# A two-layer hybrid block: w_o by token block, the router chain reordered, five gates of layer 2 as split products, an expert's last transposes inside its fifth down products

**Profile.** One profiled execution on the slowest core, in us unless ns is written; L12 is line 12 of the kernel. 1 busy time (PEld: TensorE's weight loads), 2 busy tenths in 40 slices (PEclk: granted clock), 3 DMA queues, 4 the chain that ended last, 5 costly groups with the idle time before them and its releaser, 6 DMA issues.

```text
span 1722.7 us, 23738 instructions
## 1 busy us (share of the span) xinstructions
PE 1669.3 (97%) x8895; PEld 1417.0 (82%) x8895; DVE 1338.8 (78%) x1217; ACT 990.1 (57%) x866; POOL 299.9 (17%) x395
## 2 busy tenths in 40 slices
PE   8999899999999999999999999999999999999994
PEld 8887879999888788788888888888888888888883
DVE  4778774454566877698888888898898888898895
ACT  4224334443321443577777777777777777776772
POOL 7817510890400751000000000000000000000000
PEclk9999999999999898899999999999999999999997
DMA  8431375555444136599899899999999999998990
GB/s 277 146 124 56 123 239 191 182 187 174 136 125 140 60 123 216 197 372 377 316 367 378 318 364 359 341 357 357 348 363 348 354 368 326 371 368 326 355 377 36
DMA packets 224705, 454.10 MB, mean 264 GB/s; under 512 B 7323, under 2 KB 69837, under 8 KB 224637
## 3 DMA queue, kind: packets, MB, share of 16 engines
q1 hardware_dynamic: 223024, 448.33, 73.1%
q0 software_dynamic: 1504, 4.82, 1.0%
q10 hardware_dynamic: 108, 0.03, 0.0%
HBM read 452.09 MB, written 1.05 MB: 263 GB/s over the span
## 4 chain that ended last, share of the span: by engine, by line
PE 87%; DVE 4%; POOL 3%; issue 2%; ACT 2%; DMA 0%; DVEq 0%; POOLq 0%; SPq 0%; ACTq 0%
PE bank L1027 80%; PE bank L1463 2%; PE bank L1530 1%; ACT split L801 1%; PE bank L1107 1%; PE bank L1251 1%; PE bank L1261 1%; DVE y_l L1971 1%; PE bank L1549 1%; PE bank L1550 0%; PE bank L1114 0%; POOL ys L743 0%; POOL stat L656 0%; DVE h_t L1623 0%; DVE stat L1613 0%
## 5 line engine op out<-in xcount | busy, mean ns | idle before, releaser
L1609 DVE TENSOR_TENSOR split<-raw,split 128x2048 fp32r<-128x2048 f32 x336 | 768.5, 2291 | 111.2 <-ACT split L801 106.8
L801 ACT ACTIVATE split<-raw 128x2048 fp32r<-128x2048 f32 x336 | 645.2, 1923 | 198.9 <-PE bank L1027 198.9
L1027 PE MATMUL bank<-split,xe_h 128*128 128x512 f32 x1792 | 576.0, 393 | 1.1 <-DVE xe_l L1936 1.1
L1027 PEld LDWEIGHTS bank<-split,xe_h 128*128 128x128 f32 x1792 | 337.2, 188 | 72.7 <-DVE split L1609 2.0
L1027 PE MATMUL bank<-split,xe_l 128*128 128x512 f32 x896 | 349.5, 390 | 0.0
L1027 PE MATMUL bank<-split,et_h 128*128 128x512 f32 x896 | 286.7, 391 | 3.2 <-DVE et_l L1957 2.1
L655 POOL TENSOR_SCALAR stat<-stat 128x1 f32<-128x1 f32 (+1 forms) x10 | 1.9, 194 | 1161.8 <-DVE stat L1617 1157.1
L1027 PEld LDWEIGHTS bank<-split,et_h 128*128 128x128 f32 x896 | 169.1, 189 | 38.9 <-DVE et_l L1957 2.3
L1027 PEld LDWEIGHTS bank<-split,xe_l 128*128 128x128 f32 x896 | 168.9, 188 | 33.6
L1027 PE MATMUL bank<-split,et_l 128*128 128x512 f32 x448 | 175.1, 391 | 0.0
L1601 DVE TENSOR_TENSOR split<-raw,split 128x2048 fp32r<-128x2048 f32 x33 | 79.2, 2402 | 80.8 <-ACT split L793 80.7
(11 more groups left out here) (407 smaller groups left out, 2274.9 us busy)
## 6 DMA issues: line engine op xcount, KB each, us to landing
raw<-in_moe_w_gate_dram SPq DMA_DIRECT2D x112, 1024.0 KB, 5.6
raw<-in_moe_w_up_dram SPq DMA_DIRECT2D x112, 1024.0 KB, 6.2
raw<-in_moe_w_down_dram SPq DMA_DIRECT2D x112, 1024.0 KB, 5.6
raw<-in_w_in_dram SPq DMA_DIRECT2D x36, 1024.0 KB, 5.2
raw<-in_ffn_w_gate_dram SPq DMA_DIRECT2D x11, 1024.0 KB, 5.3
raw<-in_ffn_w_up_dram SPq DMA_DIRECT2D x11, 1024.0 KB, 5.4
raw<-in_ffn_w_down_dram SPq DMA_DIRECT2D x11, 1024.0 KB, 5.0
raw<-in_w_o_dram SPq DMA_DIRECT2D x8, 1024.0 KB, 5.0
```

Of the source, the lines that this page charges most:

```text
L801: act.activation(whi[(N_SPLIT + j) % SPLIT], raw[s], ACT.Copy).then_inc(S("hi_full"), 1)
L1027: ins = pe.matmul(dst, lhs, rhs, start=start, stop=stop)
L1609: dve.tensor_tensor(wlo[m], raw[s], whi[m].bitcast(F32), ALU.subtract).then_inc(S("lo_full"), 1)
```

**Old kernel.**

| | before |
|---|---|
| time, median of 3 runs | 1723.06 us (1722.95 to 1724.53) |
| the profiled execution's own time | 1724.44 us |
| its span | 1722.7 us |
| TensorE (PE) busy | 1669.3 us, 97% |
| VectorE (DVE) busy | 1338.8 us, 78% |
| ScalarE (ACT) busy | 990.1 us, 57% |
| GpSimd (POOL) busy | 299.9 us, 17% |
| mean granted TensorE clock | 0.985 |

**Computes.**

```
for l in range(DEPTH):
    proj = h @ w_in[l]
    u, hq, hf, hi, hg, cq, ckv, kidx, widx, gates = jnp.split(proj, split_at, axis=-1)
    ...
    g = jax.nn.sigmoid(gates.astype(jnp.float32)).reshape(bsz, seq, N_BRANCHES, D_MODEL)
    mixed = g[:, :, 0] * y_ssm + g[:, :, 1] * y_hg + g[:, :, 2] * y_att
    mix_out = mixed.astype(h.dtype) @ w_o[l]
    h = layer_norm(DEEPNORM_ALPHA * h + mix_out, ln_g[l, 0], ln_b[l, 0])
    ...
def moe_ffn(x, router, wg, wu, wd):
    logits = (xt @ router).astype(jnp.float32)
    top_val, top_idx = lax.top_k(logits, TOP_K)
    top_w = jax.nn.softmax(top_val, axis=-1)
    for e in range(N_EXPERTS):
        gate_e = jnp.sum(jnp.where(top_idx == e, top_w, 0.0), axis=-1)
        out = out + gate_e[:, None] * swiglu(xt, wg[e], wu[e], wd[e])
```

**Change tried.**

- The divided chunks of layer 2 now include gates 0, 1, 3, 4 and 5. Their high part is made by ScalarE, their low part by GpSimd. The gates' results share memory with the high half of the input, so gate 5 is computed before the result of gate 4 is written.
- The last step of the state-space branch (`ys = yg * ysig`) moves from GpSimd to VectorE; ScalarE makes three `w_out` high parts ahead of the gelu's sigmoid; TensorE computes attention output 2 before it waits for the state-space branch.
- `w_o` is computed token block by token block within each column half, both row halves at once; the high and low parts of its chunks are made earlier.
- Router: two expert-weight chunks are divided later or between token blocks, several small VectorE steps are fused or taken out, and the first expert's places are taken straight from `rank`, which is now kept one larger.
- Experts: the transposes of group 6 are issued in the middle of the down products of group 5. The ScalarE and VectorE work around an expert's end is reordered.
- The read of the overflow count comes before the expert loop on VectorE, and the last normalisation does both token blocks interleaved.

```diff
+            early = tuple((("gate", l, c), "lq" if c == 4 else "pT") for c in (0, 1, 3, 4, 5)) if l > 0 else ()
...
+            def low_by_pool(*name):
+
+                n, (m, home) = job_at[name], div_at[name]
+                pool.wait_ge(S("high_made"), m + 1)
+                pool.tensor_tensor(low[n % RAW], raw[n % RAW], high[home].bitcast(F32), ALU.subtract
+                                   ).then_inc(S("low_by_pool"), 1)
...
+                else:
+                    for c in (0, 1, 3, 4, 5):
+                        low_by_pool("gate", l, c)
...
-                taken(pool, "glu", l)
-                pool.wait_ge(S("gelu"), L)
-                pool.tensor_tensor(ys, yg, ysig, ALU.mult).then_inc(S("ssm_out"), 1)
...
                 high_part("wout", l, 2, 0)
+                high_part("wout", l, 2, 1)
+                gate(10)
+                high_part("wout", l, 0)
                 act.wait_ge(S("gelu_in"), L)
                 act.activation(ysig, yg, ACT.Sigmoid, scale=2 * math.sqrt(2 / math.pi)).then_inc(S("gelu_sig"), 1)
...
-                    hi_e(Expert(0, None), "g", 0, 1), hi_e(Expert(0, None), "u", 0, 0)
-                    for g in range(4):
-                        tb, kk = divmod(g, 2)
-                        evac(hTr[:, 4 * kk:4 * kk + 4, tb * P:(tb + 1) * P], ("hT", 1, 0, g), by(P))
                     for tb in range(TB):
+                        for g in (2 * tb, 2 * tb + 1):
+                            evac(hTr[:, 4 * (g % 2):4 * (g % 2) + 4, tb * P:(tb + 1) * P], ("hT", 1, 0, g), by(P))
                         act.activation(ht_h[:, tb, :], h_t[:, tb, :], ACT.Copy).then_inc(S("ht_h"), 1)
+                        if tb == 0:
+                            hi_e(Expert(0, None), "g", 0, 1)
                     act.wait_ge(S("top_diff"), 1)
                     act.activation(rs[:, 6, :], rs[:, 5, :], ACT.Exp).then_inc(S("top_exp"), 1)
+                    hi_e(Expert(0, None), "u", 0, 0)
...
-                y_attention(0), y_attention(1)
+                y_attention(0), y_attention(1), y_attention(2)
                 pe.wait_ge(S("ys_low"), L)
-                y_ssm(0), y_attention(2), y_ssm(1), y_attention(3), y_ssm(2), y_ssm(3)
+                y_ssm(0), y_attention(3), y_ssm(1), y_ssm(2), y_ssm(3)
 
                 for pr in range(2):
-                    for kh in range(2):
-                        w = parts(("wo", l, 2 * pr + kh), 4)
-                        for tb in range(TB):
-                            b = bank_for("wo", l, 2 * pr + tb) if kh == 0 else bank[plan[("wo", l, 2 * pr + tb)][0]]
+                    for tb in range(TB):
+                        b = bank_for("wo", l, 2 * pr + tb)
+                        for kh in range(2):
+                            w = parts(("wo", l, 2 * pr + kh), 4)
...
                 for half in range(2):
                     ...
                     owed.append(1)
+                    if g == GR_MOE - 2 and half == 0:
+                        turned_e(x, g + 1)
...
+                dve.wait_ge(S("gelu"), L)
+                taken(dve, "glu", l)
+                dve.tensor_tensor(ys, yg, ysig, ALU.mult).then_inc(S("ssm_out"), 1)
...
-            select_expert(link), select_places(link)
+            for tb in range(TB):
+                link(dve.tensor_scalar(sel[:, tb, :], places[:, 0:CAP], rank[:, tb, 0:1], None, ALU.is_equal))
+            dve.sem_inc(S("sel"), 1)
...
             for tb in range(TB):
-                layer_norm(2 * DEPTH - 1, tb)
+                dve.bn_aggr(mv[:, tb, :], bn6[:, tb]).then_inc(S("norm_var"), 1)
+            dve.wait_ge(S("norm_var"), TB * n + 2)
+            for tb in range(TB):
+                link(dve.scalar_tensor_tensor(h_t[:, tb, :], h_t[:, tb, :], mv[:, tb, 0:1], lng[:, 0, :],
+                                              ALU.subtract, ALU.mult))
```

More of the change, by code:

```diff
@@ L313, in hybrid_kernel @@
         over = sb("over", [P, 8])
+        places = sb("places", [P, P])
         over_i = sb("over_i", [1, 1], I32)
@@ L355, in divided @@
         def divided(l):
+            early = tuple((("gate", l, c), "lq" if c == 4 else "pT") for c in (0, 1, 3, 4, 5)) if l > 0 else ()
             return (
-                (("u", l), "pT"), (("hq", l), "kv"), (("hf", l), "pT"), (("hv", l), "kv"),
+                (("u", l), "pT"), (("hq", l), "kv"), (("hf", l), "pT"), (("hv", l), "kv"), *early,
                 (("gate", l, 9), "pT"), (("gate", l, 10), "qT"), (("gate", l, 11), "pT"),
-                (("wout", l, 2, 0), "lq"), (("wout", l, 2, 1), "qT"), (("wout", l, 0), "pT"),
+                (("wout", l, 2, 0), "lq"), (("wout", l, 2, 1), "kv"), (("wout", l, 0), "qT"),
                 (("wo", l, 0), "ssm"), (("wo", l, 1), "hT"), (("wo", l, 2), "pT"), (("wo", l, 3), "lq"))
-        N_DIV = len(divided(0))
-        div_at = {name: (N_DIV * l + i, home) for l in range(DEPTH) for i, (name, home) in enumerate(divided(l))}
+        div_at = {name: (m, home) for m, (name, home) in enumerate(divided(0) + divided(1))}
+        by_pool = [name for name in div_at if name[0] == "gate" and name[2] < 9]
+        pool_at = {name: m for m, name in enumerate(by_pool)}
+        dve_at = {name: m for m, name in enumerate(n for n in div_at if n not in pool_at)}
         def wide(ap, shape):
@@ L752, in _ @@
                     load_norm(2 * l + 1)
+                    pool.wait_ge(S("sel"), 1)
                     for tb in range(TB):
@@ L845, in _ @@
                 evac(hv, ("hv", l), by(256))
+                if l > 0:
+                    high_part("gate", l, 0)
                 act.activation(hgs, by(256)(full(act, "hg", l)), ACT.Sigmoid).then_inc(S("hg_sig"), 1)
@@ L860, in _ @@
                 gate(0)
+                if l > 0:
+                    high_part("gate", l, 1)
                 for i in range(2):
@@ L872, in _ @@
                     evac(relu_s[:, o:o + n], ("idx", l, i), lambda b: b[:, 0:n], func=ACT.Relu)
+                if l > 0:
+                    high_part("gate", l, 3)
                 act.wait_ge(S("h_att_zero"), L)
@@ L876, in _ @@
                          lambda b: by(P)(b)[:, 0:2, :])
-                for c in range(2, 6):
-                    gate(c)
+                if l == 0:
+                    for c in range(2, 6):
+                        gate(c)
+                else:
+                    high_part("gate", l, 4)
+                    gate(2), gate(3)
+                    high_part("gate", l, 5)
+                    full(act, "gate", l, 5)
+                    gate(4), gate(5)
                 for tb in range(TB):
@@ L918, in _ @@
                 high_part("wout", l, 2, 0)
+                high_part("wout", l, 2, 1)
+                gate(10)
+                high_part("wout", l, 0)
                 act.wait_ge(S("gelu_in"), L)
                 act.activation(ysig, yg, ACT.Sigmoid, scale=2 * math.sqrt(2 / math.pi)).then_inc(S("gelu_sig"), 1)
-                gate(10)
-                high_part("wout", l, 2, 1)
                 gate(11)
-                high_part("wout", l, 0)
                 high_part("wo", l, 0)
@@ L935, in _ @@
                 high_part("wo", l, 1)
+                high_part("wo", l, 2)
                 for q in range(4):
@@ L939, in _ @@
                                    ).then_inc(S("mixed_high"), 1)
-                full(act, "y", l, 0, 3)
-                high_part("wo", l, 2)
+                full(act, "y", l, 2, 3)
                 high_part("wo", l, 3)
@@ L1003, in expert @@
                     else:
-                        hi_e(x, "d", g, 0), hi_e(x, "d", g, 1)
+                        hi_e(x, "d", g, 0)
                         evac_e(x, et_h[g % 2], "t", g, src=by(P), frees=False)
+                        hi_e(x, "d", g, 1)
                 if not x.last:
                     gathered(x)
-                    hi_e(x, "g", 0, 0, ahead=1), hi_e(x, "g", 0, 1, ahead=1)
+                    hi_e(x, "g", 0, 0, ahead=1)
                 act.wait_ge(S("gslot"), x.it + 1)
@@ L1013, in expert @@
                 if not x.last:
-                    hi_e(x, "u", 0, 0, ahead=1)
+                    hi_e(x, "g", 0, 1, ahead=1), hi_e(x, "u", 0, 0, ahead=1)
             run_pass(act, 0, pass_start, expert)
@@ L1049, in parts @@
             def parts(name, k):
-                m, home = div_at[name]
-                pe.wait_ge(S("low_made"), m + 1)
+                home = div_at[name][1]
+                if name in pool_at:
+                    pe.wait_ge(S("low_by_pool"), pool_at[name] + 1)
+                else:
+                    pe.wait_ge(S("low_made"), dve_at[name] + 1)
                 return [w[:, :].rearrange("p (k n) -> p k n", k=k) for w in (high[home], low[job_at[name] % RAW])]
@@ L1070, in by_token_3, with by_column_3 @@
                 done(ins, *name)
-            def by_column_3(name, x):
+            def by_column_3(name, x, halves=(0, 1)):
                 w = parts(name, KD)
-                b = bank_for(*name)
-                for m in range(2):
```

(86 more changed lines are left out.)

**Outcome.** Run time stayed within half a per cent, down by 0.45%.

The changed kernel took 1715.07 us, the median of 11 runs (1713.3 to 1717.07); the kernel before took 1722.95 us beside it (1717.79 to 1726.82, 11 runs). The ratio is 0.9955, with a 95% interval of 0.9944 to 0.9965: 8 us faster, where 20 us were forecast.

What follows compares the result with a forecast made beforehand. TensorE, busy 97% of the span, was taken to bound the kernel. Gates 5, branch ends 5, router 5, last expert 4 and last normalisation 1.5 us were summed as 20 us, giving 1703 us, between 1694 and 1712 us.

Steps and rivals of the forecast that it cites:

- branch ends: End of the state-space branch, both layers: last product on VectorE saves 2.4 us each, attention output 2 covers the rest; 5 us.
- The expert loop: Seven earlier experts: a gather already covers the wait at the transposes, so little more comes from them; no size given.
- Gates as split products: Layer 2, five gates divided: 5.85 us instead of 7.10 us each, 6.2 us in all, counted as 5 us.
- The bound of 12 us for a low part on GpSimd: Layer 2's divided gates: each low part at most about 12 us, from 3.06 us for a quarter of a chunk.
- Router: End of w_o to first gather, some 22 us: chunk split gone, block 0 normalised earlier, small VectorE links out; 5 us.
- Last expert: Before the last 18 products: transposes issued a group earlier remove most of the chain's splits and low part; 4 us.
- final normalisation: Kernel's end: the last normalisation, with its token blocks interleaved, gives about 1.5 us.

**Why the prediction was right in its direction and wrong in its size.**

The forecast was 1703 us (1694 to 1712); the kernel took 1715.07 us, for 1722.95 before. The direction was right. The size was off by 12 us, and the main cause is one thing, for which the prediction counted nothing: the reordering of ScalarE and VectorE at the end of each expert costs about 1.3 us in each of seven expert bodies, 8.9 us in all. With that order alone put back in the changed kernel the time fell to 1706.28 us, 8.8 us lower; with that order alone put into the kernel before, the time rose by 7.5 us, from 1721.51 to 1728.96 us. The seven bodies took 871.4 us in the first and 880.7 us in the second, against 880.5 us in the changed kernel and 871.6 us in the kernel before. A second term failed, smaller: the 5 us counted for the branch ends cannot be found in the traces. The terms also add up to 20.5 us, which the prediction rounded to 20.

**The expert loop: the step that failed.** The prediction said of the seven earlier experts that the gather already covers the wait for the transposes, "so little more comes from them". For the transposes that was right: with them put back, seven bodies took 880.2 us against 880.5 us. But the prediction priced only the transposes. It passed over the part of the diff that moves the division of the next expert's second gate chunk behind the outputs. Each engine's program lists its operations one after another, and in these traces an operation listed behind a wait came after it. ScalarE now stood idle 1.98 and 0.67 us for the down products to end, where it used to divide the chunk; VectorE got it late, and TensorE waited 8.5 us in six bodies for divided weights, where it had waited 2.7 us for the outputs. That is 5.8 of the 7.6 us that six bodies lost; the other 1.8 us are not among the matmul waits. The loop had left little room for it: from 900 to 1100 us of the kernel before, TensorE was busy 199.1 of 200 us and VectorE 175.9.

**Gates as split products: a real gain, but less than counted.** A plain gate took 7.10 us and a divided one 5.85 us, so five were put at 6.2 us and, with a reserve for waits, at 5 us. They brought 3.7 us in the traces (layer 2 to the end of `w_o` takes 229.1 us with them and 232.8 us with plain gates; the medians differ by 5.3 us). The bound of 12 us for a low part on GpSimd was far above what such a part took, 4.66 us, and TensorE waited 0.9 us for one. VectorE paid more: three of its operations of 0.42 us or less were stretched to 4.4 to 4.75 us while GpSimd ran, 13 us in all, and all three stand in the chain of waits. With plain gates the chain goes over from TensorE to VectorE at 563 us; with divided ones it runs in part through VectorE's recurrence levels from 480 us on. So less TensorE work there soon meets VectorE's own chain. That the stretched operations cost the missing 2.5 us is read from the chain; no run took them away.

**Branch ends: 5 us counted, none shown.** The step was that the last state-space product, moved from GpSimd to VectorE, saves 2.4 us in each layer, with attention output 2 as cover for the rest. TensorE's wait of 2.3 us at that point did go in both layers. But in both layers it now waits 1.8 us for the gelu on GpSimd ahead of the glu product and 1.4 us for the mixed values in `w_o`, and had waited for neither before. With the gates plain, the changed kernel took 232.8 us from the start of layer 2 to the end of `w_o`; the old code took 231.7 us in the execution whose granted clock was 1.00 up to 670 us. That is 1 us longer, not shorter. (The trace of the kernel before has 234.4 us for it, with the granted clock at 0.87 from 560 to 600 us.) The 2.8 us gained ahead of layer 2 came from elsewhere: behind layer 1's `w_o`, now computed token block by token block, TensorE's wait for the normalised rows fell from 2.2 to 0.2 us, and its granted clock from 240 to 250 us was 1.00 in place of 0.83. All this is read from traces; no run changed the branch ends alone.

**Router: 2.9 us of 5 us.** The chain from the end of `w_o` to the first expert's products went from 27.0 to 24.1 us. The selection was ready 17.3 us after the end of `w_o` instead of 22.0 us, a gain of 4.7 us. Some 1.8 us of it went back right after it: the scaling of the residual on GpSimd now waits for the selection and then takes 4.10 us, VectorE waits for it and reads the overflow count (about 0.9 us) before it takes the gathered tokens. From the ready selection to the first products it is now 6.8 us, and was 5.0 us. That this pair of waits is the cause is read from the chain of waits; no run took it away.

**Last expert: the number near, in part by luck; final normalisation: right.** The forecast for the early transposes was 4 us, taken from a stretch of 4.9 us (1688.6 to 1693.5 us) in which the chain left TensorE. TensorE itself was idle for only 2.07 us of it. With the transposes put back the last expert took 3.9 us longer, but about 1.6 us of that is the granted clock: behind the wait the last 18 products took 6.01 us with 0.79 from 1690 to 1695 us, while behind the same wait they took 4.39 us at 1.00 in another execution. So the early transposes are worth 2.1 to 2.3 us by themselves. Whether the wait brings the lower clock stays open: it fell behind the same wait in two executions and not in a third. The other 1.4 of the 5.3 us between the two kernels' traces lie at the last expert's start, where ScalarE took up the transposes' results 1.7 us late in the kernel before and TensorE waited 1.1 us for divided weights. That late start is also in the old code with only the new order and in the changed kernel with plain gates, and it is not in the other three traces. It goes with neither the order nor the transposes, and its cause is open. The final normalisation was forecast at 1.5 us and measured 1.5 us.

The 17.8 us that five stages gained between the two traces are thus not all the change's. Against the execution of the old code with a mean granted clock of 0.991 (its only change is the order at an expert's end) the same five stages of the changed kernel are 1.8, 2.6, 2.9, 3.9 and 1.5 us shorter, some 12.6 us in all. The first of them varies by 1 us between executions of the same code (438.6 to 439.7 us in four). By the medians, the changed kernel with the old order at an expert's end is 15.2 us faster than the kernel before. So the terms that the prediction counted brought 12.6 to 15.2 us of its 20, and the loop took back 8.9 us.

**What to carry to other kernels.**

In a loop whose engines are nearly full, the place of each wait in an engine's program is worth as much as its work: before moving a division behind a wait, look in the timeline at what the engine did with that time before, and multiply the difference by the trips. When a diff touches a loop body, price every reordered line in it, not only the one that the change is named after. Work moved to an idle GpSimd is not free for VectorE: look at which VectorE operations will run beside it, and put it beside those that are not held up. Before stages of two traces are subtracted, compare their granted clocks: here at least 4 of 17.8 us went with a lower clock in one of the two executions.

**What the runs showed of the hardware.**

In this case a GpSimd operation stopped a VectorE operation for nearly its whole length. GpSimd and VectorE in the changed kernel (timeline; start, length, operation):

```profile
481.53 4.71 POOL L671 TENSOR_TENSOR low<-raw,high_pT 128x2048 fp32r<-128x2048 f32 x1 [16.45 <-ACT high_pT L797]
...
537.27 4.61 POOL L671 TENSOR_TENSOR low<-raw,high_pT 128x2048 fp32r<-128x2048 f32 x1 [3.93 <-ACT high_pT L797]
```

```profile
481.45 0.41 DVE L1719 TENSOR_TENSOR lq<-hq,hP 128x256 f32<-128x256 f32 x1
481.78 4.75 DVE L1720 TENSOR_TENSOR lk<-hk,hR 128x256 f32<-128x256 f32 x1
486.56 0.43 DVE L1722 TENSOR_TENSOR hR<-hR,hP 128x256 f32<-128x256 f32 x1
```

```profile
538.04 0.41 DVE L1763 MATCH_REPLACE8 work<-top,work 128x256 f32<-128x256 f32 x1
538.49 0.43 DVE L1762 MAX8 top<-work 128x8 f32<-128x256 f32 x1
```

The `lk` operation started 0.25 us after GpSimd's and ended 0.29 us after it, at 4.75 us for 0.42 us without it. On the scores, an operation of 0.23 us without it ran from 529.03 to 533.41 us, beside a low part that ended at 533.34 us. From 537.27 to 541.88 us GpSimd did the same work beside VectorE's key selection, and the maxima and replacements of 128x256 kept their 0.43 and 0.41 us. The Trainium skill, "SBUF — State Buffer", section "SBUF: two separate sides", says that the port pair shared by VectorE and GpSimd is an exclusive lock, held for a whole instruction by whichever starts first, and that VectorE needs it in a two-port mode, or with two SBUF inputs while the GpSimd operation reads SBUF. The trace agrees in the stopped operations: one was a product of two SBUF tensors and one an fp32 operation on one tensor and constants, and both ended within 0.3 us of GpSimd's end. The replacements are the less clear case, since the trace names two tensors at them (`top` and `work`) and they were not held; a load of `top` (MATCH_VALUE_LOAD, 0.09 us) stands ahead of each, so the replacement itself may read only one. No run tests that.

GpSimd took 4.54 to 4.72 us for a 128x2048 subtraction where VectorE took 2.3 us. The 3.06 us that the product of 128x512 had shown on GpSimd in the kernel before was no guide to its rate: the same size stood at 1.30 us elsewhere in the same trace. Beside the slow one, started at 636.56 us, VectorE ran a subtraction of two SBUF tensors from 636.19 to 638.48 us; the product ended 1.14 us after it.
